# Three chained transformer layers on one core: the ends of the first and third mixer reordered, and eight instead of six convolution taps of the last block on TensorE

### Which function is being tuned?

```python
# first mixer (lru: recurrence in both directions)
y_lru = ((h_fwd + h_bwd) * jax.nn.gelu(gr.astype(jnp.float32))).astype(x.dtype)
...
y_att = _neighbourhood_attention(q, k, v, rel_pos_bias[l]).astype(x.dtype)
y = jax.nn.sigmoid(ga) * y_lru + jax.nn.sigmoid(gb) * y_att
x = x + y @ w_out[l]

def odd_mixer(h, w_in, w_out, w_cc, b_cc, ln_g, ln_b):   # third mixer
    ...
    g = a * jax.nn.sigmoid(gate)
    g = causal_dwconv(g, w_cc) + b_cc.astype(g.dtype)     # 31 taps, 512 channels
    y_c = jax.nn.silu(layer_norm(g, ln_g, ln_b))
    heads = lambda t: t.reshape(b, s, SB_HEADS, HEAD_DIM_2).astype(jnp.float32)
    y_d = stick_breaking(heads(q), heads(k), heads(v)).reshape(b, s, SB_WIDTH).astype(h.dtype)
    return jnp.concatenate([y_c.astype(h.dtype), y_d], axis=-1) @ w_out
```

### What was edited?

In the first mixer the last turn gets an order of its own on four engines: VectorE takes the first recurrence before a weight split, the last two scores directly after the second recurrence, and the product y1 that GpSimd made; TensorE does the attention of the turn before the last unit's early products. In the third mixer the last block has eight taps on TensorE and 23 on VectorE; on VectorE one weight split moves behind the layer norm's subtraction, and the last attention tile's steps are split around it; squares get four buffers; the last turned tile uses another bank and is copied after the first SiLU; and in the projection the first two late tiles are taken for all four output banks before the rest.

```diff
                 evac(act, u, 0)
             act_probs(act, p, 0)
             act_probs(act, p, 1)
+            if not units:
+                act_probT(act, p, 0)
+                slot(6)
+                act_probT(act, p, 1)
+                act_probs(act, p, 2)
+                act_probs(act, p, 3)
+                return
             slot(6)
-            if units:
-                evac(act, u, 1)
+            evac(act, u, 1)
             act_probT(act, p, 0)
             act_probs(act, p, 2)
             act_probs(act, p, 3)
...
         dve.wait_ge(M.lru, 6 * p + (3 * d + 2))
         o_, a_, b_ = (x[:, d] if d == 0 else x[:, d, ::-1] for x in (sq, la, ti))
         dve.tensor_tensor_scan(out=o_, data0=a_, data1=b_, initial=0.0, op0=ALU.mult, op1=ALU.add).then_inc(M.lru, 1)
+
+    def dve_y1(dve, p):
+
+        wait(dve, M.y_f, p)
+        dve.wait_ge(M.lru, 6 * p + 6)
+        dve.tensor_tensor(y1[:], sq[:, 0], sq[:, 1], ALU.add).then_inc(M.hsum, 1)
+        dve.wait_ge(M.hsum, p + 1)
+        dve.wait_ge(M.gelu, 2 * p + 2)
+        dve.tensor_tensor(y1[:], y1[:], g2[:], ALU.mult).then_inc(M.y1, 1)
+        dve.wait_ge(M.y1, 2 * p + 1)
+        dve.wait_ge(M.gab, 2 * p + 2)
+        dve.tensor_tensor(y1[:], y1[:], gate_a[:], ALU.mult).then_inc(M.y1, 1)
     def dve_tail(dve, q):
...
                 dve_scaled(dve, 6)
             slot(4)
             dve_ix(dve, p, 1)
+            if not units:
+                dve_lru(dve, p, 0)
+                slot(5)
+                dve_scores(dve, p, 0)
+                dve_scores(dve, p, 1)
+                dve_scale(dve, p, 0)
+                dve_scale(dve, p, 1)
+                dve_lru(dve, p, 1)
+                dve_scores(dve, p, 2)
+                dve_scores(dve, p, 3)
+                dve_scale(dve, p, 2)
+                dve_scale(dve, p, 3)
+                dve_y1(dve, p)
+                slot(6)
+                return
             slot(5)
             dve_scores(dve, p, 0)
             dve_scores(dve, p, 1)
...
             unit(4)
             pe_probT(pe, p, 0)
             pe_score_pair(pe, p, 1)
+            if not units:
+                pe_probT(pe, p, 1)
+                unit(5)
+                pe_pv_pair(pe, p, 0)
+                pe_probT(pe, p, 2)
+                pe_probT(pe, p, 3)
+                pe_pv_pair(pe, p, 1)
+                unit(6)
+                return
             unit(5)
             pe_probT(pe, p, 1)
             unit(6)
...
         with pe.Fori(1, N - 1) as p:
             body(p, True, True)
         body(N - 1, False, True)
-        pe_probT(pe, N - 1, 3)
-        pe_pv_pair(pe, N - 1, 1)
     def pool(pool):
-        def body(p):
+        def body(p, last=False):
             pool.wait_ge(M.run_loaded, 16 * ROWS * p + 16 * ROWS)
             wait(pool, M.biased, 8 * p)
             for hh in range(2):
...
             wait(pool, M.yatt_used, p)
             own_wait(pool, k.held_pool)
             pool.tensor_scalar(gate_b[:], thb[:], 1.0, 0.5, ALU.add, ALU.mult).then_inc(M.gab, 1)
+            if last:
+                return
             pool.wait_ge(M.lru, 6 * p + 6)
             wait(pool, M.y_f, p)
...
             pool.tensor_tensor(y1[:], y1[:], gate_a[:], ALU.mult).then_inc(M.y1, 1)
         pool.wait_ge(M.mask_loaded, 16)
         body(0)
-        with pool.Fori(1, N) as p:
+        with pool.Fori(1, N - 1) as p:
             body(p)
-
-    return Names(sp=sp, act=act, dve=dve, pe=pe, pool=pool, y_ready=y_ready, late=(7,))
+        body(N - 1, True)
+
+    return Names(sp=sp, act=act, dve=dve, pe=pe, pool=pool, y_ready=y_ready, late=(7,), outer=0)
 STICK_UNITS = (("a", 0), ("g", 0), ("a", 1), ("g", 1), ("q", 0), ("k", 0), ("v", 0), ("a", 2), ("g", 2), ("q", 1), ("k", 1),
                ("v", 1), ("c", 0), ("a", 3), ("g", 3), ("q", 2), ("k", 2), ("v", 2), ("c", 1), ("q", 3), ("k", 3), ("v", 3),
                ("c", 2), ("c", 3))
 CC_TAPS = 31
-PE_TAPS = 6
-VE_TAPS = CC_TAPS - PE_TAPS
+PE_TAPS = (6, 6, 6, 8)
+VE_TAPS = tuple(CC_TAPS - n for n in PE_TAPS)
 def score_tile(i):
...
     def unit_bank(n):
         return bank[FIRST_BANK[n] if n < 4 else (1, 0, 2)[(n - 4) % 3]]
+    def turned_bank(p, i, hh):
+
+        return bank[6 if hh == 0 else 4 if (p, i) == (3, 3) else 3]
+
+    def squared(n):
+
+        return (ln_sq, gs)[n // 2][:, n % 2]
+
     def unit_done(role, p):
         n = at_unit[role, p]
         return st.done(n // 4, n % 4)
...
                 act.activation(awT[:, :, 0:w], bank[6][:, 0:2 * w].rearrange("p (h n) -> p h n", h=2), ACT.Copy)\
                    .then_inc(M.a_ev, 2)
             else:
-                for hh, b in enumerate((6, 3)):
-                    act.activation(awT[:, hh, 0:w], bank[b][:, 0:w], ACT.Copy).then_inc(M.a_ev, 1)
+                for hh in range(2):
+                    act.activation(awT[:, hh, 0:w], turned_bank(p, i, hh)[:, 0:w], ACT.Copy).then_inc(M.a_ev, 1)
         def y_high(p):
             act.wait_ge(M.pv, 8 * p + 8)
...
         sig(3, 3)
         act.preload_act_table_set(NORM_TABLES)
         take_awT(3, 2)
-        take_awT(3, 3)
         for n in range(4):
             act.wait_ge(M.ln_c, n + 1)
-            wait(act, M.ln_var, n - 1)
-            act.activation(ln_sq[:, n % 2], cv[:, n], ACT.Square).then_inc(M.ln_sq, 1)
-        y_high(3)
+            act.activation(squared(n), cv[:, n], ACT.Square).then_inc(M.ln_sq, 1)
         act.wait_ge(M.ln_var, 4)
         act.activation(ln_sum[:], bank[5][:], ACT.Ln, bias=k.eps_col[:]).then_inc(M.ln_rs, 1)
         act.wait_ge(M.ln_rs, 1)
...
             act.wait_ge(M.silu, n + 1)
             act.activation(k.H[:, site.y + n], cv[:, n], ACT.Copy).then_inc(M.yc_hi, 1)
         silu(0)
+        yc_high(0)
+        take_awT(3, 3)
         silu(1)
-        yc_high(0)
+        yc_high(1)
         silu(2)
-        yc_high(1)
+        yc_high(2)
         silu(3)
-        yc_high(2)
         yc_high(3)
+        y_high(3)
     def dve(dve, after):
...
         taps(3, 15, 19)
         weights(3, 2)
         ln_adds(2)
-        taps(3, 19, VE_TAPS)
+        taps(3, 19, VE_TAPS[3])
         both(3)
-        lo(27)
         with_pe_taps(3)
         ln_adds(3)
-        weights(3, 3)
+        scan(3, 6)
         dve.wait_ge(M.ln_mean, 1)
         for n in range(4):
             dve.tensor_tensor(cv[:, n], cv[:, n], bank[4][:], ALU.subtract).then_inc(M.ln_c, 1)
-        y_lower(3)
+        scan(3, 7)
+        aw(3, 6)
+        aw(3, 7)
+        lo(27)
         dve.wait_ge(M.ln_rs, 2)
         for n in range(4):
             dve.scalar_tensor_tensor(cv[:, n], cv[:, n], col("ln_cc_g_2", n), ln_sum[:], ALU.mult, ALU.mult)\
...
             dve.wait_ge(M.yc_hi, n + 1)
             dve.tensor_tensor(k.L[:, site.y + n], cv[:, n], k.H[:, site.y + n].bitcast(F32), ALU.subtract)\
                .then_inc(M.yc_low, 1)
+        y_lower(3)
     def y_ready(pe):
         return lambda f: pe.wait_ge(M.yc_low, f + 1) if f < 4 else pe.wait_ge(M.y_low, f - 3)
...
             pe.wait_ge(S.lo_done, st.done(n // 4, n % 4))
             pe.wait_ge(M.gp_lo, p + 1)
             w_h, w_l = k.split_at(st, n // 4, n % 4)
-            for m in range(PE_TAPS):
-                wm, xm = slice(m * P, m * P + P), slice(VE_TAPS + m, VE_TAPS + m + SEQ)
+            for m in range(PE_TAPS[p]):
+                wm, xm = slice(m * P, m * P + P), slice(VE_TAPS[p] + m, VE_TAPS[p] + m + SEQ)
                 pe.matmul(out, w_h[:, wm], gpH[:, p % 2, xm], start=m == 0, stop=False)
                 pe.matmul(out, w_h[:, wm], gpL[:, p % 2, xm], start=False, stop=False)
-                last = pe.matmul(out, w_l[:, wm], gpH[:, p % 2, xm], start=False, stop=m == PE_TAPS - 1)
+                last = pe.matmul(out, w_l[:, wm], gpH[:, p % 2, xm], start=False, stop=m == PE_TAPS[p] - 1)
             last.then_inc(S.mm_done, 1)
         def score(p, i):
...
             if i == 2:
                 pe.wait_ge(M.v_ev, 4 * p + 4)
             for hh in range(2):
-                dst = bank[6][:, w * hh:w * hh + w] if i < 2 else bank[(6, 3)[hh]][:, 0:w]
+                dst = bank[6][:, w * hh:w * hh + w] if i < 2 else turned_bank(p, i, hh)[:, 0:w]
                 for n in range(i + 1):
                     last = pe.transpose(dst[:, P * n:P * n + P], beta[:, (2 * i + hh) % 4, P * n:P * n + P], k.ident[:])
             last.then_inc(M.a_tr, 1)
...
             for l in last:
                 l.then_inc(M.pv, 1)
-        def fill(j):
-            for f in early:
+        def fill(j, tiles=early):
+            for f in tiles:
                 y_ready(pe)(f)
-            k.proj_start(pe, after, j, site.y, early)
+            k.proj_start(pe, after, j, site.y, tiles, tiles[0] == early[0])
         k.first_products(pe, c, site, [bank[b][:] for b in FIRST_BANK])
         unit(4)
...
         turned(3, 2)
         pe.wait_ge(M.ev_c, 3)
         fill(1)
+        pv(3, 2)
         pe.wait_ge(M.ln_add, 3)
         pe.wait_ge(M.sig, 62)
```

(58 more changed lines are left out.)

### Where does the old version spend its time?

One profiled execution on the slowest core, in us unless ns is written; L12 is line 12 of the kernel. 1 busy time (PEld: TensorE's weight loads), 2 busy tenths in 40 slices (PEclk: granted clock), 3 DMA queues, 4 the chain that ended last, 5 costly groups with the idle time before them and its releaser, 6 DMA issues.

```text
span 2405.4 us, 31188 instructions
## 1 busy us (share of the span) xinstructions
PE 2360.6 (98%) x11050; PEld 1904.2 (79%) x11050; DVE 1296.7 (54%) x1840; ACT 994.4 (41%) x1481; POOL 158.8 (7%) x140
## 2 busy tenths in 40 slices
PE   9999999999999899999999999999999999999998
PEld 8888887777777688888877778888877767888887
DVE  5444346566656644443464575554258986655424
ACT  4222225766667532232244444333234454433322
POOL 0000001334333100000000000000000000000000
PEclk9999999999999999999999999999999999999999
DMA  4332322222222233232232222223213222233321
GB/s 166 98 97 98 112 92 93 85 90 84 83 91 83 70 97 96 96 116 96 68 102 85 88 76 96 99 96 114 96 35 107 77 64 71 87 96 99 116 96 48
DMA packets 62185, 219.94 MB, mean 91 GB/s; under 512 B 7664, under 2 KB 12272, under 8 KB 62112
## 3 DMA queue, kind: packets, MB, share of 16 engines
q1 hardware_dynamic: 60944, 216.86, 27.6%
q10 hardware_dynamic: 1168, 2.12, 0.3%
HBM read 216.83 MB, written 2.12 MB: 91 GB/s over the span
## 4 chain that ended last, share of the span: by engine, by line
PE 83%; DVE 8%; ACT 5%; issue 3%; DMA 0%; ACTq 0%; DVEq 0%; SPq 0%
PE bank L1872 26%; PE bank L1874 25%; PE bank L1873 25%; DVE wL L1865 1%; ACT m_prob L239 1%; PE bank L549 1%; ACT wH L1860 1%; DVE m_prob L358 1%; DVE m_acc L1379 1%; PE bank L592 0%; PE bank L981 0%; DVE m_mx L363 0%; PE bank L1009 0%; PE bank L2250 0%; PE bank L2249 0%
## 5 line engine op out<-in xcount | busy, mean ns | idle before, releaser
L1872 PE MATMUL bank<-H,wH 128*128 128x512 f32 x3012 | 1189.9, 395 | 15.8 <-DVE wL L1865 6.1
L1874 PE MATMUL bank<-H,wL 128*128 128x512 f32 x3012 | 1174.1, 390 | 0.0
L1873 PE MATMUL bank<-L,wH 128*128 128x512 f32 x3012 | 1173.8, 390 | 0.0
L1865 DVE TENSOR_TENSOR wL<-raw,wH 128x1024 fp32r<-128x1024 f32 (+1 forms) x361 | 470.7, 1311 | 619.2 <-ACT wH L1860 619.1
L1872 PEld LDWEIGHTS bank<-H,wH 128*128 128x128 f32 x3012 | 566.3, 188 | 147.1 <-issue 15.8
L1874 PEld LDWEIGHTS bank<-H,wL 128*128 128x128 f32 x3012 | 566.1, 188 | 119.6
L1873 PEld LDWEIGHTS bank<-L,wH 128*128 128x128 f32 x3012 | 566.4, 188 | 117.6 <-issue 3.6
L1860 ACT ACTIVATE wH<-raw 128x1024 fp32r<-128x1024 f32 (+1 forms) x361 | 396.6, 1107 | 214.3 <-PE bank L1874 206.1
L2069 ACT ACTIVATE H<-prod 128x512 f32 (+1 forms) x88 | 55.7, 632 | 243.9 <-DVE prod L2134 243.9
L2114 DVE TENSOR_TENSOR gate_s<-bank,rstd 128x512 f32<-128x512 f32 x88 | 60.8, 691 | 107.5 <-PE bank L1874 107.3
L2134 DVE TENSOR_TENSOR prod<-silu_g,bank 128x512 f32<-128x512 f32 x88 | 60.3, 685 | 80.2 <-PE bank L1874 74.1
(11 more groups left out here) (269 smaller groups left out, 1689.3 us busy)
## 6 DMA issues: line engine op xcount, KB each, us to landing
raw<-in_w_ffn_gu SPq DMA_DIRECT2D x88, 512.0 KB, 3.4
raw<-in_w_in SPq DMA_DIRECT2D x56, 512.0 KB, 3.6
raw<-in_w_ffn_down SPq DMA_DIRECT2D x32, 704.0 KB, 4.1
raw<-in_w_up_2a SPq DMA_DIRECT2D x44, 512.0 KB, 3.4
raw<-in_w_up_2b SPq DMA_DIRECT2D x44, 512.0 KB, 3.4
raw<-in_w_in_even SPq DMA_DIRECT2D x24, 512.0 KB, 4.3
raw<-in_w_in_odd SPq DMA_DIRECT2D x24, 512.0 KB, 3.4
raw<-in_w_down_2a SPq DMA_DIRECT2D x16, 704.0 KB, 4.1
```

What stands on the lines that cost most here:

```text
L1865: dve.tensor_tensor(w_l, raw_at(st, j), w_h.bitcast(F32), ALU.subtract).then_inc(S.lo_done, 1)
L1872: pe.matmul(out, w_h, xh[:, k0 + k], start=start and k == ks[0], stop=False)
L1873: pe.matmul(out, w_h, xl[:, k0 + k], start=False, stop=False)
L1874: last = pe.matmul(out, w_l, xh[:, k0 + k], start=False, stop=stop and k == ks[-1])
```

### How long did it take before?

| what | value |
|---|---|
| median of three runs | 2408.24 us (2406.68 to 2408.42) |
| the profiled execution: its own time, its span | 2407.15 us, 2405.4 us |
| TensorE matmul busy (PE) | 2360.6 us, 98% |
| VectorE (DVE), ScalarE (ACT) busy | 1296.7 us (54%), 994.4 us (41%) |
| mean granted TensorE clock | 0.996 |
| chain that ended last, by engine | PE 83%, DVE 8%, ACT 5%, issue 3% |
| first mixer's end: 21 early products of one unit, first matmul to the next transpose | 789.70 to 794.61 us |
| first mixer's end: last value products, then first product after them | 805.36 us (1.09 long), 809.39 us |
| third mixer's end: mean matmul begins, first product with a convolution tile begins | 1968.59 us, 1987.03 us |

### What happened to the run time?

Change in run time: -0.43%.

The changed kernel took 2397.82 us, median of six runs (2396.3 to 2398.95), beside 2408.33 us for the kernel before on the same chips: ratio 0.9957, 95% interval 0.9947 to 0.9967, or 10.5 us less. The prediction was 2395.7 us in a range of 2391 to 2401.5.

The account below looks back on a forecast made before the run. TensorE was taken to bound the kernel (98% busy), so only its idle or low-clock stretches at two mixers' ends could be won: 4 + 8.5 = 12.5 us off 2408.2, giving 2395.7 us, range 2391 to 2401.5.

Parts of the forecast that it names:

- The third mixer's term: Third mixer's end: earlier sum on VectorE and a shorter chain begin last-needed products about 9 us earlier; 8.5 us gain.
- The start of the last-needed products: Third mixer: following the chain with the traced durations, they begin about 9 us earlier, some lost to small waits.
- The low clock as a part of the gain: Third mixer, behind the sum's wait: clock 0.50 in four us, then 0.77; at full clock the first stretch is 2 us shorter.
- The eight taps as six matmuls more: Third mixer: the eight taps add six matmuls on TensorE, 1.4 us.
- The first mixer's term: First mixer's end: 21 early products (4.9 us) moved behind the last value products cover TensorE's 2.9 us wait; 4 us gain.
- the chain of sum, rounding and low part: First mixer, after the last value products: nothing covers it, TensorE waits 2.9 us; the 21 moved products last longer.
- The way to a slower kernel: Final turn, turned-weights copy and tiles' outer order each leave TensorE waiting, low clock returns: about 2410 us; chance of slower 0.02.

### Why was the prediction right in sign and size, and where its terms were off?

**The main cause.** The gain is made in the third mixer's end, where TensorE had waited for a chain over VectorE and ScalarE. With that end alone changed the kernel took 2399.74 us beside 2407.22, 7.5 of the 10.5 us. Two things shortened the way. The layer norm's sum stands earlier: from the last v transposes to the mean's matmul it is 19.03 us and not 20.82. And the chain from the mean to the first product with a convolution tile is 12.4 us and not 18.4. Three steps of it carry that. The subtraction no longer waits behind scans and products of the attention weights (it begins 1.17 us behind the mean's start and not 3.30), nor do ScalarE's squares behind a copy (0.72 us behind the subtraction's start and not 3.17, or 2.24 in the old order with its clock kept at 1.00). And the logarithm of the variance follows its matmuls in 0.04 us and not in 1.59: in the kernel before ScalarE first had to round the last attention tile, for which it waited on the last value products. Sum and chain make 7.8 us in the pair of traces; the other 1.4 of that pair's 9.2 us lie behind the first product with a convolution tile, where the granted clock of the kernel before was 0.77 for four us and is 1.00 now. TensorE's waits of 4.9 us for the sum and 3.1 us for the layer norm's results are gone, and 3.3 us of new ones, both for ScalarE's copies, took their place. How much each single move in that chain brings was not tried, only the taps; the steps above are read from the traces.

**The third mixer's term, 8.5 us.** It was right: 7.5 us by medians, 9.2 us in the profiled pair. The start of the last-needed products, those with the convolution tiles, was forecast about 9 us earlier and came 1.8 + 6.0 = 7.8 us earlier against the start of that end. The forecast was of this mechanism, and its size holds, though part of the pair's 9.2 us is the clock, as said next.

**The low clock as a part of the gain.** The prediction named it and was right that it goes: the granted clock was 0.50 for four us and 0.77 later, and is 1.00 after. That a stretch of four us at 0.50 would be 2 us shorter at full clock holds for it only in part. With dummy matmuls in the two waits of the old order the clock stayed at 1.00 and the whole end became shorter by 0.8 to 2.5 us only (100.75 us beside 101.51 and 103.26 in two traces of the old order), since TensorE, once fast, waited 1.5 us for VectorE's products; the timed difference, 1.1 us, is within the noise. So of the pair's 9.2 us 6.7 are the new order's at the same clock (94.07 beside 100.75). The slow matmuls' full excess counts only where TensorE itself, or a chain through it, sets the end, and here VectorE set part of it.

**The eight taps as six matmuls more, 1.4 us.** The prediction booked them as a cost beside the gain on VectorE. They cost nothing: with six taps again in the changed kernel the wait for the sum came back with 2.1 us and the mean stood 0.74 us later. The added matmuls fill time in which TensorE would wait. They bring less than VectorE's 1.4 us because in the changed kernel the mean stands behind value products that wait 1.8 us for ScalarE's copy (it follows a table load), while the sum is ready at 1964.5 us and the matmul starts at 1965.15.

**The first mixer's term, 4 us: the mis-sized step.** The prediction put 21 products behind the last value products to cover the chain of sum, rounding and low part, and that was right: TensorE's wait of 2.9 us for it is gone. So is a wait of 1.6 us for a copy of turned probabilities, and the 1.5 us of waits for the third and fourth of them stay as forecast (0.78 and 0.69). But the changed end brought 3.0 us up to the next projection's second body, and 2.0 us by medians when changed alone (2405.19 beside 2407.22, an interval that also holds no change). From the turn's first score product to that projection's column sum the three traces with the old end took 59.94 to 62.39 us and the four with the new one and GpSimd's full work 58.30 to 59.72. The prediction did not see that the first recurrence, put ahead of a weight split and the scores on VectorE, now delays the scores: TensorE waited 1.84 us for scaled probabilities there, which is a term that the sum did not have. Most of that is not the order but the neighbour: GpSimd made the gelu and the gates in just those 4 us and stretched the recurrence from 2.6 to 4.1 us. With GpSimd's operations cut to one column, which leaves that block's output wrong, the wait was 0.33 us and the stretch 1.5 us shorter. The Trainium skill, "SBUF — State Buffer", section "SBUF: two separate sides", says that a VectorE operation with two inputs from SBUF and a GpSimd operation that reads SBUF exclude each other on a port pair: the one that starts first holds it for its whole instruction, and the other waits. The trace agrees: the first operation, begun at 781.49 us, ended at 783.12, 0.56 us behind the end of the GpSimd multiplication at 782.56, where it takes 0.69 us alone.

**What stays uncertain.** In the changed kernel the first products behind the longer wait for a weight split (3.4 us, before 2.2) ran at the 1.2 GHz level and cost 1.3 us; with 13 dummy matmuls in that wait they ran at 2.4 GHz and the 1.3 us were back (25.97 us for 27.27 from there to the column sum). In the same run a low clock ahead of the wait took 1.6 us, so that the two stretches together were no shorter; the kernel took 2394.57 us, and its interval overlaps that of the changed kernel. That dummies there make the kernel faster is not shown. I first took the slow products for a cost of the change. But two of the three traces with the first mixer's old end lose about as much in that stretch (27.55 us), and the kernel before does not (25.94). So it can't be put down to the change.

**The way to a slower kernel** that the prediction named, new waits with a low clock behind them, came in part: 3.3 us of new waits in the third mixer, but in none of the four traces with its new end and eight taps did the clock fall behind them. One thing of them is left open: in the changed kernel the first convolution tile's low part is done at 1976.24 us, and the first product with it starts at 1977.56, behind value products that wait 1.5 us for a copy. Whether another order wins these 1.3 us was not tried.

### What carries over to other kernels?

When the pacing engine waits at the end of a stage, list the chain that it waits for and look on every other engine for work ahead of that chain which is not needed yet; moving it behind brought most of this gain, and moving arithmetic onto the waiting engine cost nothing here, as it fell into a wait. Before bringing an operation on VectorE forward, look what GpSimd does in that time. Judge changes of a few us by stretches between the same events in several traces, as the same stretch of the same order differed by two us between traces here.

### What did the runs show of the hardware?

- The same instructions in the same order did not get the same clock in each execution. The 26 to 29 us behind the first projection's first body took 25.94 us in one trace of the old order and 27.55 in two others, and the unchanged third end 103.26 and 101.51 us in two traces. The Trainium skill, "TensorE: Matmul & The Clock Gate", section "Part 1: The HAM clock gate", says of a kernel's start that the count of slow matmuls there differs from run to run; these traces show such differences in the middle of a program.
- At the 1.2 GHz level 128x512 products started 0.43 us apart, at 2.4 GHz 0.23.
- GpSimd loses from the overlap too: the two gates took 1.07 and 1.04 us beside VectorE's recurrence, and 0.62 us each in the kernel before, where VectorE was idle in that time. In the changed kernel the ends of the two engines' operations alternate: GpSimd at 782.56 us, VectorE at 783.12, GpSimd at 783.59, VectorE at 784.13, GpSimd at 784.60, VectorE at 785.67.
